# Outer product of the last token's key and value: from TensorE to ScalarE with a value row spread by DMA

### Which function is being tuned?

```python
S_t = diag(f_t) S_{t-1} + (1-f_t) outer i_t      # per head, 128 x 128
o_t = S_t^T q_t
...
new_state = exp(b_last)[..., None] * state + einsum('bhsk,bhsv->bhkv', k * exp(b_last - b), v)
```

### What was edited?

The transposes of the keys, the copy to `k_row` and the four matmuls go. Instead, ACT writes the value row of the last token to a small tensor in HBM (`v_last`, 2 KB) and later reads it back with a source that repeats, so that every one of the 128 partitions gets the row (`kv_last`, 256 KB written). ACT then multiplies it, head by head, with the key column, which is a per-partition scale; the result replaces B3 in DVE's `last_state()`. `kv_last` lies where `k_row` lay.

```diff
-            k_row = sb(scope, "k_row", [1, HW])
+            kv_last = sb(scope, "kv_last", [P, HW])
@@ SyncE, before gate_weights(1)
-                    sp.wait_ge(s["rank_one"], 1)
+                    sp.wait_ge(s["state_last"], 1)
@@ ACT, after the splits of Z and before av_tok is copied
+            act.wait_ge(s["v_out_dve"], 1)
+            act.dma_start(v_last_d, v_tok[0:1, 1, :]).then_inc(s["v_last_out"], 16)
@@ ACT, after the loads of level_mask and pT
+            act.wait_ge(s["split_used"], SPLIT[("Z", HH - 1)] + 1)
+            act.wait_ge(s["v_last_out"], 16)
+            act.dma_start(kv_last[:, :], v_last_d.to_broadcast([P, HW])).then_inc(s["v_last_in"], 16)
@@ ACT, after S2 is copied
-            act.wait_ge(s["krow_turned"], 1)
-            nc.scalar.activation(k_row[:, :], B[3][0:1, :], ACT.Copy).then_inc(s["krow_out"], 1)
+            act.wait_ge(s["v_last_in"], 16)
+            act.wait_ge(s["own_kept"], HH)
+            for a in range(HH):
+                c = slice(P * a, P * a + P)
+                kv = nc.scalar.activation(kv_last[:, c], kv_last[:, c], ACT.Copy, scale=fk_last[:, 1, a:a + 1])
+            kv.then_inc(s["rank_one"], 1)
@@ PE
-            def turn_last_keys():
-                pe.wait_ge(s["own_kept"], HH)
-                pe.wait_ge(s["av_out"], 1)
-                for a in range(HH):
-                    tr = nc.tensor.transpose(B[3][0:1, P * a:P * a + P], fk_last[:, 1, a:a + 1], ident[:, :])
-                tr.then_inc(s["krow_turned"], 1)
-            def rank_one():
-                pe.wait_ge(s["krow_out"], 1)
-                for a in range(HH):
-                    c = slice(P * a, P * a + P)
-                    mm = nc.tensor.matmul(B[3][:, c], k_row[0:1, c], v_tok[0:1, 1, c], start=True, stop=True)
-                mm.then_inc(s["rank_one"], 1)
@@ PE, halo_score
-                pe.wait_ge(s["state_last"], 1)
+                pe.wait_ge(s["av_out"], 1)
@@ DVE, last_state
-                                                        in1=B[3][:, c], op0=ALU.mult, op1=ALU.add)
+                                                        in1=kv_last[:, c], op0=ALU.mult, op1=ALU.add)
```

More of the change, by code:

```diff
@@ L110, with trunk_kernel @@
 WHOLE = {u: i for i, u in enumerate(u for u in UNITS if u[0] in "QAGOUW")}
-def trunk_kernel(nc, srcs, first_d, vecs_d, masks_d, level_mask_d, sink_d, sink_halo_d, pT_d, g_final_d, out_d):
+def trunk_kernel(nc, srcs, first_d, vecs_d, masks_d, level_mask_d, sink_d, sink_halo_d, pT_d, g_final_d, v_last_d, out_d):
     ctx = ExitStack()
@@ L286, in trunk_kernel @@
             keys_out av_turned av_out z_ready sig f_ready k_ready own_kept kd_ready kd_turned
-            kd_out state_done state_out krow_turned krow_out rank_one state_last
+            kd_out state_done state_out v_last_out v_last_in rank_one state_last
             zq_ready sig_q q_ready q_level k_level total_ready att_zero level_product picked
@@ L987, in _ @@
             state(HH - 1)
-            turn_last_keys()
             level(0)
@@ L994, in _ @@
             score_pair(0)
-            rank_one()
             level(3)
@@ L1721 @@
     out = nc.dram_tensor("out", (P, D), F32, kind="ExternalOutput").ap()
-    trunk_kernel(nc, srcs, dram("first"), dram("vecs"), dram("masks"), dram("level_mask"), dram("sink"), dram("sink_halo"), dram("pT"), dram("g_final"), out)
+    v_last = nc.dram_tensor("v_last", (1, HW), F32, kind="Internal").ap()
+    trunk_kernel(nc, srcs, dram("first"), dram("vecs"), dram("masks"), dram("level_mask"), dram("sink"), dram("sink_halo"), dram("pT"), dram("g_final"), v_last, out)
     in_maps = [{f"{name}_in": a for name, a in m.items()} for m in in_maps]
```

### Where does the old version spend its time?

One profiled execution on the slowest core, in us unless ns is written; L12 is line 12 of the kernel. 1 busy time (PEld: TensorE's weight loads), 2 busy tenths in 40 slices (PEclk: granted clock), 3 DMA queues, 4 the chain that ended last, 5 costly groups with the idle time before them and its releaser, 6 DMA issues.

```text
span 308.8 us, 5165 instructions; the slowest of 8 cores (307.6 to 308.8 us)
## 1 busy us (share of the span) xinstructions
PE 299.0 (97%) x2033; PEld 269.1 (87%) x2033; DVE 182.4 (59%) x363; ACT 118.2 (38%) x217; POOL 66.3 (21%) x70
## 2 busy tenths in 40 slices
PE   8799999999999999999999999999999999999991
PEld 7688888988888899988989999999999999999791
DVE  1494894553581638566813129777777687694343
ACT  2785434204031232505523435443444443441152
POOL 1499960300550506221020310000000000000000
PEclk9999999999999999999999999999999999999998
DMA  7999877212000009689499999999999999910001
GB/s 170 327 294 322 283 204 206 69 42 97 0 0 3 0 0 286 166 288 238 154 271 270 308 336 330 340 291 322 339 330 344 326 285 314 358 50 0 2 0 68
DMA packets 17751, 62.01 MB, mean 201 GB/s; under 512 B 2112, under 2 KB 2496, under 8 KB 17728
## 3 DMA queue, kind: packets, MB, share of 16 engines
q1 hardware_dynamic: 17152, 60.31, 62.7%
q10 hardware_dynamic: 576, 1.38, 1.7%
HBM read 61.15 MB, written 0.52 MB: 200 GB/s over the span
## 4 chain that ended last, share of the span: by engine, by line
PE 94%; DMA 2%; ACT 1%; DVE 0%; issue 0%; POOLq 0%; SPq 0%; POOL 0%; ACTq 0%
PE B L858 20%; PE B L1110 13%; PE B L794 5%; PE B L795 5%; PE B L796 5%; PE B L1070 5%; PE B L770 4%; PE B L771 4%; PE B L769 4%; PE B L1143 3%; PE B L1142 3%; PE B L1144 3%; DMA ring<-w_x_in 2%; PE B L943 2%; PE B L831 2%; PE B L759 2%
## 5 line engine op out<-in xcount | busy, mean ns | idle before, releaser
L858 PE MATMUL B<-u,ring 128*128 128x128 f32 x272 | 33.2, 276 | 0.0
L858 PEld LDWEIGHTS B<-u,ring 128*128 128x128 f32 x272 | 31.8, 192 | 0.1
L1110 PEld LDWEIGHTS B<-u,ring 128*128 128x128 f32 x256 | 30.8, 190 | 1.2
L1110 PE MATMUL B<-u,ring 128*128 128x130 f32 x256 | 31.1, 275 | 0.0
L794 PE MATMUL B<-uh,sp_hi 128*128 128x512 f32 (+1 forms) x80 | 30.3, 379 | 0.0
L795 PE MATMUL B<-ul,sp_hi 128*128 128x512 f32 (+1 forms) x80 | 29.8, 373 | 0.0
L796 PE MATMUL B<-uh,sp_lo 128*128 128x512 f32 (+1 forms) x80 | 29.8, 372 | 0.0
L520 ACT ACTIVATE sp_hi<-ring 128x1024 fp32r<-128x1024 f32 x20 | 20.8, 1051 | 18.7 <-DMA ring<-w_D_in 11.4
L505 POOL TENSOR_TENSOR stats<-stats 128x1 f32<-128x1 f32 x2 | 0.4, 192 | 122.2 <-ACT gated L702 114.8
L1221 DVE TENSOR_TENSOR sp_lo<-ring,sp_hi 128x1024 fp32r<-128x1024 f32 x20 | 26.5, 1340 | 0.0
L858 PE MATMUL B<-u_own,ring 128*128 128x130 f32 x192 | 23.7, 278 | 0.0
(11 more groups left out here) (284 smaller groups left out, 634.8 us busy)
## 6 DMA issues: line engine op xcount, KB each, us to landing
ring<-w_W_in SPq DMA_DIRECT2D x17, 512.0 KB, 11.9
ring<-w_U_in SPq DMA_DIRECT2D x16, 512.0 KB, 11.8
ring<-w_D_in SPq DMA_DIRECT2D x14, 512.0 KB, 10.0
ring<-w_O_in SPq DMA_DIRECT2D x8, 512.0 KB, 5.4
gt_raw<-w_T_in SPq DMA_DIRECT2D x8, 512.0 KB, 7.9
ring<-w_x_in SPq DMA_DIRECT2D x7, 512.0 KB, 12.7
ring_extra<-w_U_in SPq DMA_DIRECT2D x6, 512.0 KB, 9.5
ring_extra<-w_W_in SPq DMA_DIRECT2D x5, 512.0 KB, 10.7
```

The lines of the kernel that those rows point to most:

```text
L858: mm = nc.tensor.matmul(dst, w[:, P * k:P * k + P], rhs(k), start=(k == 0), stop=(k == KT - 1))
L1110: mm = nc.tensor.matmul(B[A_BANK[i % 3]][:, 0:OH], slot(unit)[:, P * k:P * k + P], u2[:, k, :], start=(k == 0), stop=(k == KT - 1))
```

### How long did it take before?

| | |
|---|---|
| median of 3 runs | 310.74 us (310.6, 310.74, 312.11) |
| profiled execution, its own time | 310.6 us |
| its span, first to last instruction, slowest core (core 0) | 308.8 us |
| spans of the 8 cores | 307.6 to 308.8 us |
| PE busy | 299.0 us, 97% of the span |
| DVE, ACT, POOL busy | 182.4, 118.2, 66.3 us |
| DMA | 62.01 MB, mean 201 GB/s |
| mean granted TensorE clock | 0.992 to 0.997 |

### What was predicted before the run?

PE, busy for 97% of the span, was taken to bound the kernel. Removed steps of 0.43 and 1.08 us less a new 0.20 us wait gave 1.31 us off 310.6: 309.3, or 309.4 by the median; range 308.8 to 310.7.

### Faster or slower?

About level: a run takes 0.49% less time than it did.

| | before | after |
|---|---|---|
| median of 12 runs | 310.57 us (309.85 to 312.95) | 309.00 us (308.69 to 311.5) |
| profiled execution: its own time, its span | 310.6, 308.8 us | 308.92, 307.1 us |
| PE busy, instructions | 299.0 us, 2033 | 297.8 us, 2021 |
| ACT busy | 118.2 us | 119.4 us |

The ratio is 0.9951 with a 95% interval of 0.9927 to 0.9976: 0.49% or 1.52 us less (the two medians are 1.57 us apart). That the kernel became faster is beyond the measurement's doubt; whether by more than 0.5% is not. 309.4 us was predicted. A few executions have the cores of one die at a lower granted clock (341.13 and 348.01 us among those of the kernel before that stand beside experiments 1 and 10 to 12); the ratios leave them out.

A forecast was written before the change was run, and what follows sets the result against it.

The forecast's parts named there:

- What is removed, 1.51 us: On PE's chain in the middle part, the key transposes' 0.43 us and rank_one's 1.08 us go.
- the gap ahead of L892: PE idle ahead of rank_one's first weight load: 0.22 us of its price, expected to go; if left over, 1.29 us removed.
- The new wait at `aqT`: PE waits for DVE's late aqT ahead of the second scores: 0.20 us, bounds 0 and about 0.4 us.
- ran and will run without a pause to the end of `aqT`: DVE from level 3's product through last_state to aqT's end: 2.27 us, done at 137.02.
- Rival B: No new wait on PE, as DVE's instructions shorten or hand-overs have more slack: full 1.51 us, 309.2 us; chance 0.20.
- ACT: Four multiplications replace a 0.57 us copy: at most 1.97 us, 1.4 us more, covered by a later 11.9 us wait.
- The load of `kv_last`: DMA broadcast load issued at 114.3 lands between 120 and 132, more likely near 121; needed by 133.4; costs nothing.
- The shift passes through the MLP: PE's earlier start of 1.3 us reaches the end; the MLP's tile with the longest way has 6.5 us to spare.
- The sum: Whole kernel: 0.43 + 1.08 - 0.20 = 1.31 us less, giving 309.4 us, a gain of 0.42%.
- rival A: The main forecast, removed steps less the new wait on PE: 309.4 us, own range 309.2 to 309.7; chance 0.47.
- rival C: More than what is removed, such as DVE or POOL waiting less elsewhere: up to 2 us, 308.8 us; chance 0.12.

The follow-up runs named there:

- Experiment 1: Changed kernel with DVE's last_state moved from behind level 3 to behind level 5; middle part (head 3's state to recurrence_out) 21.25 us instead of 21.52, ratio 0.9951.
- 10 to 12: 10: Experiment 1 with both halo scores directly behind the second scores, ratio 0.9942; 11: changed kernel unaltered, 0.9943; 12: Experiment 1 again, 0.9949; middle 21.18, 21.52, 21.25 us.
- experiment 2: Changed kernel with the four key transposes put back on PE, their result unused; middle part 21.96 us against 21.52.
- experiment 3: Changed kernel with four one-row matmuls put back on PE between the first scores and level 3, result unused; middle part 22.33 us against 21.52.
- 4: Changed kernel with the four unused matmuls put back on PE as in experiment 3, but with all 128 rows; middle part 22.14 us.
- experiment 5: Experiment 1 with DVE's second row maximum also moved, from ahead of level 3's rescaling to behind the halo queries; middle part 21.25 us.
- experiment 11: The changed kernel unaltered, timed on the same chip as 10 and 12; middle part 21.52 us, time 308.45 us against 310.17, ratio 0.9943.

### Why was the prediction right, and where it was off?

- **What is removed, 1.51 us: right.** Experiment 1 shows 1.52, experiment 2 0.44 for the one step, experiment 3 with 0.27 added 1.08 for the other. That the gap ahead of L892 goes along is borne out by 3 against 4 (0.19 us for one change of the row count).
- **The new wait at `aqT`: right in place and cause, its size off.** 0.20 us was predicted, 0.27 measured; this is the mis-sized term. The step that failed is that DVE, from level 3's rescaling on, "ran and will run without a pause to the end of `aqT`" in 2.27 us. It took 134.26 to 136.78 = 2.52 us. Two errors of opposite sign are in it. The rescaling took 0.80 us, not 0.43, because DVE, late now, started behind POOL (+0.38). And the run of before did contain a pause: from `last_state` to `aqT` it was 1.17 us there and is 1.05 after (-0.12), since `aqT` had waited for PE's queries, whose last matmul ended at 137.83, 0.03 us ahead of it; experiment 3, where PE is again late, has the 1.17 again. DVE's start came 0.08 us earlier than computed, which makes aqT's end 0.17 us later than predicted and, with 0.01 less in the hand-over, PE's wait 0.36; of that 0.09 is won back in the switch from the masks to the scores. That 0.20 came out near 0.27 is in part luck: the collision with POOL was not foreseen, and the pause, the switch and DVE's earlier start took back 0.29 us of its 0.38.
- **Rival B's mechanism: not there.** `last_state` takes 339/340/341 ns with SBUF operands, against 342/343/344 with PSUM: 3 ns less each, not the 65 that I had estimated from the Trainium skill (VectorE: DVE Perf Modes, the errata section). Here trace and page differ, and the measurement decides. By the sum above (0.36 - 0.38) there would have been no wait without the collision with POOL, but no run shows this by itself: experiment 5, which ends the collision, also moves `last_state`.
- **ACT: right.** The four multiplications took 1.27 us, below the bound of 1.97, and nothing waits behind them:

```profile
L618 ACT ACTIVATE kv_last<-kv_last,fk_last x4: 389/389/393, 125.8 to 126.7; 128x128 f32<-128x128 f32 x4
L1365 DVE SCALAR_TENSOR_TENSOR S<-S,fk_last,kv_last x4: 339/340/341, 135.3 to 136.1; 128x128 f32<-128x128 f32 x4
```

- **The load of `kv_last`: inside its bounds, the value taken too early.** It landed at 124.1, in the 120 to 132 but not "near 121". It was free, as said, with 9 us to 133.4. That ACT copied `S2` only after it was there was right as well; ACT did not idle for it.
- **The shift passes through the MLP: right.** 31.14 and 111.63 us before and after. W tiles landed within 18.2 us, and PE waits for none.
- **The sum: 1.31 predicted, 1.25 by the trace, 1.52 by the times.** The median of 309.00 us lies inside the whole range but below the 309.2 to 309.7 that rival A had for itself. Of the 0.4 us to 309.4, 0.17 is the kernel before, whose median is 310.57 over 12 runs and was 310.74 over the three that the forecast started from; the rest is the larger gain by the times. This is not rival C's mechanism: in the trace no step gave back more than 1.52 us, and no stretch behind the middle part got shorter. The 0.3 us between trace and times look like scatter of the kernel's first and last stretches: experiment 11 has 1.72 us by the times for the same 21.52, and both intervals include 1.25 us. That it is nothing but scatter is not shown.

### What carries over to other kernels?

Where one engine is the chain, a removed step gives its time back until the next engine that used to arrive in time doesn't; so take the idle time ahead of that engine's instructions (0.84 us here, for the 1.08 us that went between DVE's row maxima and level 3) and write down what is queued behind it, and which other engine is released by the same product. An instruction whose result is needed much later, such as `last_state`, belongs behind whatever the chain waits for, but look first who waits for it in turn: the same move was worth 0.27 us after the change and cost 4.5 before it. For effects under 0.5%, compare stretches between like instructions in the traces of all cores; they agree to 0.01 us where the times scatter by 0.5.

### What did the runs show of the hardware that I had not expected?

- DVE and POOL, each with two SBUF inputs of 256 fp32 columns: with DVE 0.05 us ahead, DVE takes 0.42 and POOL 0.88 us; with POOL 0.12 us ahead, POOL takes 0.64 and DVE 0.80 us.
- Four fp32 matmuls of 128 columns took 1.08 us on one row and 1.09 us on 128 rows, and one change of the row count more between neighbours cost 0.19 us on PE.
- With 2.84 us without work PE's granted clock fell to the lower level, 1.2 GHz, in all 8 cores, and stayed there through 3 us of full work in most and about 10 us in the worst.
- A 256 KB load that reads one row of HBM 128 times landed in 3.5 us when issued at 126 us and in 10.1 us when issued at 114 us.
